# Down projection of a decoder step: operand sums of step i+1 ahead of the low parts of step i on VectorE

## The edit

In the loop over the steps from the fifth on, VectorE issues the sums of step i + 1 in front of the low parts of step i; before, it issued the sums of step i there. Step 5 has no sums (it belongs to p = 0), so every sum is still formed once. The order of ScalarE, TensorE and the DMA queue is left as it was.

```diff
                 lo_w(4)
                 gate(n)
                 for i in range(5, len(STEPS)):
-                    join(i)
+                    if i + 1 < len(STEPS):
+                        join(i + 1)
                     lo_a(i)
                     lo_w(i)
                     p, t = STEPS[i]
```

## The program it belongs to

```python
def conv_ffn(h, buf, w_up, conv_w, conv_b, w_down):
    u = h @ w_up
    ...
    a, g = jnp.split(c, 2, axis=-1)
    y = (jax.nn.silu(g) * a) @ w_down      # (1024 x 2816) @ (2816 x 1024) for the prompt
    return y, up[:, up.shape[1] - (CONV_W - 1):]

y_prompt = rmsnorm(hp[:, N_META:], g_final)  # hp: with the residual of y added
```

## The kernel as it stood

| | |
|---|---|
| three runs | 1489.82, 1498.14, 1501.96 us (median 1498.14) |
| the profiled execution's own time | 1495.08 us |
| its span | 1493.4 us |
| mean granted TensorE clock | 0.985 |
| busy: TensorE, VectorE, ScalarE, GpSimd | 97%, 53%, 40%, 26% of the span |

### One profiled run, no edit

The page is one execution under the profiler, slowest core; times in us unless marked ns, Lnnn a source line. Parts: engine busy times, 40 slices in busy tenths (PEclk is TensorE's granted clock), DMA queues, the critical chain, the costliest instruction groups (busy, mean ns, idle before and its releaser), DMA issues. The chain is left out here.

```text
span 1493.4 us, 26479 instructions
## 1 busy us (share of the span) xinstructions
PE 1443.6 (97%) x9549; PEld 1232.8 (83%) x9549; DVE 792.3 (53%) x1427; ACT 600.5 (40%) x1337; POOL 384.7 (26%) x520
## 2 busy tenths in 40 slices
PE   6999999999999999989999999999999999999997
PEld 6987877666776777768879999999999999787786
DVE  5422200053444444441268566666666666698877
ACT  6430111122435545531245545454544445443454
POOL 1236531040022323212002443344334332000000
PEclk9999999998989999999999999999999999999999
DMA  7421223252523434243322233323322335845764
GB/s 262 149 98 50 102 102 132 92 166 65 161 62 103 133 90 125 72 99 99 105 102 65 77 113 113 98 84 112 110 73 84 112 113 198 306 153 167 260 225 169
DMA packets 143359, 186.82 MB, mean 125 GB/s; under 512 B 22947, under 2 KB 89812, under 8 KB 143078
## 3 DMA queue, kind: packets, MB, share of 16 engines
q1 hardware_dynamic: 138462, 175.72, 36.4%
q0 software_dynamic: 4800, 9.84, 2.5%
HBM read 149.25 MB, written 36.19 MB: 124 GB/s over the span
## 5 line engine op out<-in xcount | busy, mean ns | idle before, releaser
L2992 PE MATMUL p_ff<-s_ff_th,s_ff_rhi 128*128 128x266 f32 x640 | 183.1, 286 | 0.8 <-ACT s_ff_u L2575 0.8
L2994 PE MATMUL p_ff<-s_ff_tl,s_ff_rhi 128*128 128x266 f32 x640 | 183.1, 286 | 0.0
L2995 PE MATMUL p_ff<-s_ff_th,s_ff_rlo 128*128 128x266 f32 x640 | 182.9, 286 | 0.0
L2992 PE MATMUL p_ff<-s_xh,s_ff_rhi 128*128 128x266 f32 x608 | 175.6, 289 | 3.7 <-DVE s_ff_rlo L2763 2.8
L2994 PE MATMUL p_ff<-s_xl,s_ff_rhi 128*128 128x266 f32 x608 | 174.8, 287 | 0.0
L2995 PE MATMUL p_ff<-s_xh,s_ff_rlo 128*128 128x266 f32 x608 | 174.5, 287 | 0.0
L118 PE MATMUL p_ip<-s_ip_hi,s_xh 128*128 128x512 f32 (+2 forms) x400 | 149.1, 373 | 4.1 <-DVE s_xl L216 4.1
L120 PE MATMUL p_ip<-s_ip_hi,s_xl 128*128 128x512 f32 (+2 forms) x400 | 148.2, 370 | 0.0
L119 PE MATMUL p_ip<-s_ip_lo,s_xh 128*128 128x512 f32 (+2 forms) x400 | 148.1, 370 | 0.0
L3097 PE MATMUL p_ff<-s_fd_wh,s_fd_ah 128*128 128x512 f32 x308 | 121.7, 395 | 4.6 <-DVE s_fd_wl L2871 4.4
L2992 PEld LDWEIGHTS p_ff<-s_xh,s_ff_rhi 128*128 128x128 f32 x608 | 115.7, 190 | 12.5 <-DVE s_ff_rlo L2763 7.8
(11 more groups left out here) (321 smaller groups left out, 3073.0 us busy)
## 6 DMA issues: line engine op xcount, KB each, us to landing
s_ff_raw<-in_w_up SPq DMA_DIRECT2D x44, 512.0 KB, 4.6
s_fd_lanes<-in_w_down SPq DMA_DIRECT2D x77, 256.0 KB, 3.4
s_fd_lanes<-a_rows SPq DMA_DIRECT2D x66, 256.0 KB, 3.3
a_rows<-s_ff_cv SPq DMA_DIRECT2D x22, 512.0 KB, 2.8
s_ff_scr<-in_w_down SPq DMA_DIRECT2D x11, 1024.0 KB, 6.0
s_pages<-in_cache_kv_latent SPq DMA_DIRECT2D x68, 128.0 KB, 2.2
s_ip_raw<-in_w_in SPq DMA_DIRECT2D x4, 2048.0 KB, 8.7
s_pages<-in_cache_kv_latent POOLq DMA_DIRECT2D x60, 128.0 KB, 2.5
```

What stands on the lines that cost most here:

```text
L2992: pe.matmul(out, rhi[:, s, ks_], hi_cols(k), start=first and k == 0, stop=False, skip_group_check=True)
L2994: pe.matmul(out, rhi[:, s, ks_], lo_cols(k), start=False, stop=False, skip_group_check=True)
L2995: mm = pe.matmul(out, rlo[:, s, ks_], hi_cols(k), start=False, stop=last and k == 3, skip_group_check=True)
```

## Measured

Change in run time: -0.63%.

| | before | after |
|---|---|---|
| median (lowest to highest) of seven runs each | 1498.14 (1489.82 to 1501.96) us | 1487.18 (1484.71 to 1493.72) us |
| the profiled execution: own time, span | 1495.08, 1493.4 us | 1488.22, 1486.5 us |
| first matmul of the down projection | 1259.26 us | 1258.38 us |
| from there to the start of its last matmul | 226.55 us | 220.58 us |

The ratio is 0.9937, with a 95% interval of 0.9916 to 0.9958: the change is faster, by about 9 us on these runs by the ratio; the two medians are 11.0 us apart. The traces put 6.0 us of it into the stage that was changed (226.55 - 220.58); 0.9 us lies in front of the stage.

The account below looks back on a forecast made before the run. VectorE's late operands, from idling for ScalarE's rounding, were taken to starve TensorE in the down projection. Stall recovery (2.5 to 5.3 us) plus 0.5 gave 3 to 6; 4.5 off 1,498.1 gave 1,493.5 us, between 1,486 and 1,500.

Parts of the forecast that it names:

- The chain and the step lengths: Down projection, second to fourth product: sum, rounding, low part in a chain; steps drop from 2.65 to about 2.4 or 1.8 us.
- accumulations that fit under TensorE's pace: Down projection: each accumulation adds 0.60 us that VectorE never caught up; with shorter steps they fit under TensorE's pace.
- TensorE's rate: Down projection, 1,320 to 1,340 us: 90 matmuls in 20 us, taken as TensorE's own pace of 2.67 us a step.
- The stall up to 1,420 us: Down projection, four slices from 1,340 us: 24 missing matmuls at 0.222 us, 5.3 us that the change can give back.
- The other measure: The same starvation up to 1,420 us, sized by TensorE's unfilled time instead of matmul counts: 2.5 us.
- The last steps: End of the down projection: 2.0 us lost, but a 1.28 us normalization a step makes VectorE the limit; 0.5 us taken.
- The way to the other side: Down projection: low parts behind the next step's loads; a late lane delays the step before by about 2.5 us; about 1,503.
- the lane that the prediction named: Down projection: a lane that took 6.79 us from 1,299.4 on, expected to hold up the step before it.
- The fifth product: Down projection: three loads a step, DMA share already 0.81; it could wait for every lane, part of ending at about 1,503.
- The sum: Whole forecast gain in the down projection: 3 to 6 us, with 4.5 taken off the median of 1,498.1.

## Afterwards

### Why the prediction was right, and where its sizes were off

**The main cause.** Before the change VectorE set the pace in the third, fourth and fifth product of the down projection, and the change took idle time out of its steps. It formed a step's sums and then sat until ScalarE had rounded the first of them. The time between the starts of two operations, 0.60 us without a wait, was 0.85 us across the rounding with two sums a step, and with one sum the low part started 1.45 us behind the sum. A step took it 2.65 to 2.66 us, against TensorE's 2.72. From VectorE's timeline before, the low part of one step, then the last sum and the low part of the next, first with two sums and then with one:

```profile
1350.83 0.69 DVE L2866 TENSOR_TENSOR s_fd_al<-s_fd_ks_late,s_fd_ah 128x512 fp32r<-128x512 f32 x1 [0.16 <-ACT s_fd_ah L2643]
...
1352.64 0.69 DVE L2856 TENSOR_TENSOR s_fd_kb<-s_fd_lanes,s_fd_kb 128x512 f32<-128x512 f32 x1
1353.49 0.69 DVE L2866 TENSOR_TENSOR s_fd_al<-s_fd_ks_late,s_fd_ah 128x512 fp32r<-128x512 f32 x1 [0.16 <-ACT s_fd_ah L2643]
...
1358.80 0.69 DVE L2866 TENSOR_TENSOR s_fd_al<-s_fd_lanes,s_fd_ah 128x512 fp32r<-128x512 f32 x1 [0.76 <-ACT s_fd_ah L2643]
...
1360.01 0.69 DVE L2847 TENSOR_TENSOR s_fd_lanes<-s_fd_lanes,s_fd_ks_early 128x512 f32<-128x512 f32 x1
1361.46 0.69 DVE L2866 TENSOR_TENSOR s_fd_al<-s_fd_lanes,s_fd_ah 128x512 fp32r<-128x512 f32 x1 [0.76 <-ACT s_fd_ah L2643]
```

So the four accumulations of each product, 0.60 us each, starved TensorE: three of its steps in each product became 3.2 to 3.3 us long. With the sums a step ahead, the rounding runs under the low parts of the step before; VectorE needs 2.41 us a step with two sums and 1.80 us with one, and TensorE reaches the sixth product 4.8 us earlier (159.83 instead of 164.67 us after the stage's first matmul). That it is VectorE's time which counts is shown by filling the gaps: with the new order and useless additions on VectorE, as long as the gaps or a little longer, the whole gain was gone (ratio to the kernel before 0.9997, 0.9977 to 1.0017).

**The chain and the step lengths: right, but the accumulations fit only in part.** The prediction said 2.4 us for a step with two sums, 1.8 us for one with a single sum, and accumulations that fit under TensorE's pace. Measured are 2.41 and 1.80 us. With an accumulation a step of two sums is 3.00 us, longer than TensorE's 2.72, and the steps without one have to win it back. In the third product they do not quite: TensorE still loses 0.4 us there, in its steps 29 and 30. What had eaten the lead is a kind of work that the prediction saw only in the last steps: a normalization, here of the sample rows, 1.27 us on VectorE (line from before the change):

```profile
1329.58 1.27 DVE L2891 SCALAR_TENSOR_TENSOR s_fd_hs<-s_fd_hs,s_ff_rs,s_fd_g 32x1024 f32<-32x1024 f32 x1
```

Around it the operands' lead over TensorE fell from 1.79 to 0.20 us before, and from 1.44 to 0.37 us after. In the fourth product, with one sum a step, the operands are soon 6.0 us early after the change, as far as a ring of four steps lets them be. TensorE's rate was put at 2.67 us a step, from 90 matmuls in 20 us; the starts of the steps give 2.72. The difference has no weight in the sum.

**The stall up to 1,420 us, put at 5.3 us by the missing matmuls: right.** The products were named one too early: the chain was placed in the second to fourth. The second has it too, but lives on a lead and loses nothing, and the stall lies in the third to fifth, which the slices up to 1,420 us cover. With the sums ahead in the middle three products alone, TensorE reached the sixth product 5.24 us earlier. That this meets 5.3 so closely is in part chance: by the starts of the steps the three products lost 5.6 us before, of which 0.4 us remained. The other measure, TensorE's unfilled busy time, gave 2.5 us and was half of the truth. The Trainium skill ("Perfetto Trace Analysis", section "Identifying the Most-Contended Engine") says that matmul busy share is no good measure of how near a kernel is to its limit, since matmuls are pipelined. This case agrees: the share was 97% of the span before and after, while 6.0 us went.

**The last steps, put at 0.5 us: too small.** They gave 1.17 us; with the sums ahead in the seventh product alone, the step before the last three, which TensorE starts only when the operands of all three are there, fell from 4.91 to 3.74 us. The reason given for the small figure was that VectorE itself is the limit there. It is, but it had both gaps and a sum to lose. In VectorE's timeline before, L2861 is the sum, L2866 and L2871 are the two low parts:

```profile
1472.19 0.69 DVE L2861 TENSOR_TENSOR s_fd_lanes<-s_fd_lanes,s_fd_kb 128x512 f32<-128x512 f32 x1
1472.79 0.68 DVE L2866 TENSOR_TENSOR s_fd_al<-s_fd_lanes,s_fd_ah 128x512 fp32r<-128x512 f32 x1
1473.57 0.69 DVE L2871 TENSOR_TENSOR s_fd_wl<-s_fd_lanes,s_fd_wh 128x512 fp32r<-128x512 f32 x1
```

After, the same place, and the last step:

```profile
1466.28 0.68 DVE L2861 TENSOR_TENSOR s_fd_lanes<-s_fd_lanes,s_fd_kb 128x512 f32<-128x512 f32 x1
1466.88 0.68 DVE L2866 TENSOR_TENSOR s_fd_al<-s_fd_lanes,s_fd_ah 128x512 fp32r<-128x512 f32 x1
1467.48 0.69 DVE L2871 TENSOR_TENSOR s_fd_wl<-s_fd_lanes,s_fd_wh 128x512 fp32r<-128x512 f32 x1
1468.08 0.16 DVE L2889 RECIPROCAL s_ff_rs<-s_ff_sd 128x1 f32<-128x1 f32 x1
1468.28 1.28 DVE L2891 SCALAR_TENSOR_TENSOR s_fd_y<-s_fd_y,s_ff_rs,s_fd_g 128x1024 f32<-128x1024 f32 x1
1469.48 0.68 DVE L2866 TENSOR_TENSOR s_fd_al<-s_fd_lanes,s_fd_ah 128x512 fp32r<-128x512 f32 x1
```

Between L2866 and L2871 it was 0.78 us for the rounded weights, and is 0.60: 0.18 us in each of the last three steps. And the very last step has no sum in front of it any more (L2891 is followed by L2866), which is another 0.60 us on the way to the last operand. Together that is 1.1 of the 1.17 us.

**The way to the other side, a step held up by the next step's late lane: it happened, and cost 0.35 us (0.48 in the second trace of the change).** One sum in the second product waited 4.59 us for its lane (not the lane that the prediction named, but that of the step before), and the low parts of the step ahead of it, which had been ready 5.35 us before TensorE wanted them, came only 0.90 us before. The prediction had put the delay at about 2.5 us; it was 4.45 (5.35 - 0.90). That was still within the lead. Without slack, the next accumulations then cost TensorE 0.35 us (steps 18 and 19), and with the second product's sums left in their old place this loss was gone. The fifth product, feared to wait for three loads a step, had its operands at least 4.7 us early, with the DMA engines at shares of 0.87 and 0.69 in its two slices.

**The sum.** 4.8 us in the middle and 1.2 us at the end are 6.0 us, the upper end of the 3 to 6 us forecast, of which 4.5 were taken off the median of three runs, 1,498.1. The first timing, 1487.18 us, came 6.3 us below the 1,493.5 us forecast and only 1.2 us above the lower end of the range. The 11 us between its two medians (ratio 0.9937) are more than the stage shows. Timed again, on 12 runs against 29 of the kernel before, the change gave 6.6 us by the ratio (4.2 to 9.1); there the median before was 1496.01 us, so the 1,498.1 that was started from was on the high side. The intervals of the two ratios overlap, and nothing outside the stage was found that the change could have made faster. The gain was sized on the stage, and the stage bears it out; that the first timing, with its larger difference, still fell inside the range owes something to luck.

### What to carry to other kernels

Where one engine forms a value, a second rounds it and the first needs the rounded value back, form the next step's value before asking for this step's: the round trip then runs under work that has to be done anyway. What it is worth is read from the pacing engine's step, with its gaps, against the step of the engine it feeds; count matmuls in a slice or take the starts of the steps, for here the busy time showed only half of such a loss. Then look at what the moved operation waits for, since all behind it now waits too, and check that the lead at that point is longer than that wait.

### What the runs showed of the hardware that was not expected

With the sums ahead in the third, fourth and fifth product alone, TensorE started no matmul for 2.41 us in front of the last three steps, as it had before the change, but here the granted clock then fell to 0.50 (windows of 2 us: stretch and length; busy us and instructions of TensorE, its weight loads, VectorE, ScalarE, GpSimd; granted clock; DMA share; GB/s):

```profile
1476.00:1478.00 2.00, 0.02 (x1) 0.00 (x0) 1.87 (x4) 0.63 (x1) 0.00 (x0) 1.00 0.62 256
1478.00:1480.00 2.00, 1.96 (x6) 1.66 (x7) 1.28 (x1) 0.00 (x0) 0.00 (x0) 0.70 0.02 6
1480.00:1482.00 2.00, 2.00 (x6) 1.55 (x5) 0.40 (x1) 0.00 (x0) 0.00 (x0) 0.50 0.64 262
1482.00:1484.00 2.00, 2.00 (x9) 1.60 (x9) 0.29 (x1) 1.02 (x3) 0.00 (x0) 0.95 0.00 0
```

At 0.50, which is the 1.2 GHz level, matmuls of 512 columns start 0.43 us apart instead of 0.227. The Trainium skill ("TensorE: Matmul & The Clock Gate", section "Wait — 56ns, not 53.3ns?") gives 426.7 ns for that level, and the trace agrees. The last 36 matmuls took 1.65 us more than before the change. In the trace of the kernel before, the clock stayed at 1.00 behind a stop of the same length; what made the difference no run here shows.

The runs of one kernel spread over about 10 us, and a difference of that size shows in the traces far ahead of the change. From 300 to 500 us the mean granted clock differed from profile to profile, in a stretch of work that no kernel here touches: first in a second trace of the changed kernel, then in the one with the sums ahead in the three middle products only:

```profile
300.00:500.00 200.00, 192.16 (x1220) 142.30 (x1219) 91.79 (x278) 75.53 (x237) 43.42 (x79) 0.97 0.38 115
```

```profile
300.00:500.00 200.00, 193.28 (x1169) 142.87 (x1169) 88.52 (x267) 70.47 (x222) 43.11 (x78) 0.91 0.36 110
```

The down projection starts at 1254.98 us in the first and at 1264.75 us in the second. A gain of 6 us is thus better read from the stage's own length than from a few times.
